# Two of the seven products of layer 1's gated FFN change places in each tile

### Which function is being tuned?

```python
D_MODEL, D_FF = 1024, 2816

def swiglu(h, w_gate, w_up, w_down):
    return (jax.nn.silu(h @ w_gate) * (h @ w_up)) @ w_down

    # at the end of each layer
    h = rmsnorm(x, p["norm_ffn"]) * (1.0 + sc2) + sh2
    x = x + g2 * swiglu(h, p["w_gate"], p["w_up"], p["w_down"])
```

### Which lines change?

P7, which opens bank W, now comes first in a pair, and P6, which is added in Y, second; P5, also into Y, follows it at once. The waits go with their products: that for W's bank comes first, and that for the seed in Y before P6. ScalarE's two copies change places in the same way, and stay on either side of the high parts of the weights' blocks between them. The two lists that number the semaphores' values follow.

```diff
-            PARTS_MADE += [(i, "P6"), (i, "P7"), (i, "P5"), (i, "P2"), (i, "P3")]
+            PARTS_MADE += [(i, "P7"), (i, "P6"), (i, "P5"), (i, "P2"), (i, "P3")]
...
-        BY_ACT = [(i, name) for i in range(N_PAIRS) for name in ("seed", "U2", "P7", "C11", "C12")]
+        BY_ACT = [(i, name) for i in range(N_PAIRS) for name in ("seed", "P7", "U2", "C11", "C12")]
...
-                    eng.wait_ge(S["bank_by_act"], act_at[i, "seed"])
-                    product(Y_, "S2", "T2", False)
                     if i >= 2:
                         eng.wait_ge(S["bank_by_dve"], dve_at[i - 2, "C21"])
                     if n < 2:
                         eng.wait_ge(S[f"acc_free{r0 ^ i % 2}"], pe.now(f"acc_free{r0 ^ i % 2}"))
                     product(W_, "S3", "T3", True)
+                    eng.wait_ge(S["bank_by_act"], act_at[i, "seed"])
+                    product(Y_, "S2", "T2", False)
                     eng.wait_ge(S["bank_by_act"], act_at[i, "U2"])
                     if i == 0:
                         eng.wait_ge(S["h_ready"], pe.next("h_ready"))
                     product(Y_, "S1", "T1", False)
...
-                        eng.wait_ge(S["part_made"], part_at[i, "P6"])
-                        act(z2[:, i % 2, :], YB[i % 2], ACT.Copy).then_inc(S["bank_by_act"], ac.up("bank_by_act"))
+                        eng.wait_ge(S["part_made"], part_at[i, "P7"])
+                        act(halves_of(c2)[1], WB[i % 2], ACT.Copy).then_inc(S["bank_by_act"], ac.up("bank_by_act"))
                         if n < fast - 1:
                             a11(i + 1)
                         high_of("A22", block(slot_of(i), 1), i, "P4")
-                        eng.wait_ge(S["part_made"], part_at[i, "P7"])
-                        act(halves_of(c2)[1], WB[i % 2], ACT.Copy).then_inc(S["bank_by_act"], ac.up("bank_by_act"))
+                        eng.wait_ge(S["part_made"], part_at[i, "P6"])
+                        act(z2[:, i % 2, :], YB[i % 2], ACT.Copy).then_inc(S["bank_by_act"], ac.up("bank_by_act"))
```

### Where does the old version spend its time?

How to read it: one execution, slowest core, us unless ns; L and a number is a source line. 1 busy time by engine, 2 the same in 40 slices (tenths; PEclk the granted TensorE clock), 3 DMA queues, 4 the chain that set the end, 5 groups by cost and what they waited for, 6 DMA issues and landing times.

```text
span 1985.2 us, 31713 instructions
## 1 busy us (share of the span) xinstructions
PE 1901.7 (96%) x12738; PEld 1784.1 (90%) x12738; DVE 1310.7 (66%) x2092; ACT 628.9 (32%) x888; POOL 62.4 (3%) x96
## 2 busy tenths in 40 slices
PE   6999977999999999998999999999999999999998
PEld 4998756989999999997899889899898999999997
DVE  5977656787747765776646646646648856566666
ACT  2325743232212211223332332332322523342343
POOL 0001020000000000001010010010002000000000
PEclk8999989999999999999999999999999999999999
DMA  8521044324443443423122122222212132232221
GB/s 291 165 67 43 1 149 110 110 63 128 152 123 113 142 128 107 138 75 116 64 74 86 64 74 82 68 74 70 80 37 70 43 97 72 66 105 66 85 68 72
DMA packets 209453, 185.46 MB, mean 93 GB/s; under 512 B 10865, under 2 KB 190513, under 8 KB 209329
## 3 DMA queue, kind: packets, MB, share of 16 engines
q1 hardware_dynamic: 205408, 172.27, 28.3%
q0 software_dynamic: 3616, 11.29, 1.7%
q10 hardware_dynamic: 305, 0.10, 0.0%
HBM read 176.42 MB, written 7.21 MB: 93 GB/s over the span
## 4 chain that ended last, share of the span: by engine, by line
PE 82%; DVE 12%; ACT 3%; issue 2%; DMA 1%; DVEq 0%; SPq 0%; ACTq 0%
PE acc L660 47%; PE mix L1142 8%; PE acc L1255 4%; PE acc L1142 3%; PE acc L1286 2%; PE acc L1302 2%; PE acc L1165 2%; DVE tbuf L2065 2%; DVE h_lo L2015 1%; PE mix L1275 1%; PE mix L751 1%; PE mix L1255 1%; DVE w_lo L1927 1%; PE mix L887 1%; DVE xT L2039 1%
## 5 line engine op out<-in xcount | busy, mean ns | idle before, releaser
L660 PE MATMUL acc<-h_hi,w_hi 128*128 128x320 f32 x1504 | 349.3, 314 | 10.0 <-issue 3.7
L660 PE MATMUL acc<-h_lo,w_hi 128*128 128x320 f32 x1504 | 345.8, 311 | 4.6 <-DVE h_lo L2015 4.4
L660 PE MATMUL acc<-h_hi,w_lo 128*128 128x320 f32 x1504 | 344.7, 311 | 0.0
L1365 ACT ACTIVATE w_hi<-raw 128x2048 fp32r<-128x2048 f32 x80 | 153.0, 1914 | 406.8 <-PE acc L660 395.9
L1927 DVE TENSOR_TENSOR w_lo<-raw,w_hi 128x2048 fp32r<-128x2048 f32 x80 | 183.3, 2291 | 132.6 <-ACT w_hi L1365 129.6
L660 PEld LDWEIGHTS acc<-h_hi,w_hi 128*128 128x128 f32 x1504 | 252.2, 190 | 15.1 <-issue 11.7
L660 PEld LDWEIGHTS acc<-h_lo,w_hi 128*128 128x128 f32 x1504 | 253.0, 189 | 7.1 <-DVE h_lo L2015 6.6
L660 PEld LDWEIGHTS acc<-h_hi,w_lo 128*128 128x128 f32 x1504 | 253.6, 189 | 0.0
L2039 DVE SCALAR_TENSOR_TENSOR xT<-acc,mod,xT 128x128 f32<-128x128 f32 x336 | 127.0, 434 | 135.0 <-PE acc L660 125.2
L2065 DVE SCALAR_TENSOR_TENSOR tbuf<-ada_raw,scond,tbuf 128x256 f32<-128x256 f32 x392 | 172.7, 482 | 7.0
L660 PE MATMUL acc<-gq,w_hi 128*128 128x320 f32 x528 | 100.7, 309 | 2.1 <-DVEq L2042 2.1
(11 more groups left out here) (435 smaller groups left out, 3798.1 us busy)
## 6 DMA issues: line engine op xcount, KB each, us to landing
ada_raw<-in_l_w_ada_dram SPq DMA_DIRECT2D x68, 512.0 KB, 4.7
raw<-in_l_w_in_dram SPq DMA_DIRECT2D x64, 512.0 KB, 4.5
raw<-in_l_w_gate_dram SPq DMA_DIRECT2D x44, 512.0 KB, 5.2
raw<-in_l_w_up_dram SPq DMA_DIRECT2D x44, 512.0 KB, 5.1
raw<-in_l_w_down_dram SPq DMA_DIRECT2D x32, 512.0 KB, 4.8
raw<-in_l_w_out_dram SPq DMA_DIRECT2D x24, 512.0 KB, 4.5
raw<-in_l_w_ada_dram SPq DMA_DIRECT2D x18, 512.0 KB, 4.7
raw<-in_l_w_down_dram SPq DMA_DIRECT2D x16, 384.0 KB, 3.7
```

The costliest lines, as they stand in the source:

```text
L660: last = mm(acc[:, 2 * r + b, 0:HALF], w[:, k * cols + col:k * cols + col + P], x[:, k, b * HALF:(b + 1) * HALF], start=(k == 0 and n == 0 ...
L1365: act(w_hi[s][:, :], raw[s][:, :], ACT.Copy).then_inc(S[f"w_hi{s}"], ac.up(f"w_hi{s}"))
```

### What were the times without the change?

| What | Value |
|---|---|
| time, median of 3 runs | 1982.63 us (1981.86 to 1986.05) |
| profiled execution, its own time | 1986.79 us |
| its span | 1985.2 us |
| TensorE busy in the span | 1901.7 us, 96% |
| 1558 to 1950 us (pairs and their down products): TensorE busy | 384.44 of 392.00 us, granted clock 1.00 |
| the same stretch: VectorE, ScalarE busy | 253.42 us, 146.45 us |
| copies of Y (line 1770), of W (line 1775) | 20 each, median 432 ns, 439 ns |
| what waits for the copies of W | nothing |

### What was expected?

The prediction took TensorE as the stage's bound; 15.0 us over 19 pairs, plus the first pair's loss growing from 0.55 to about 1.85 us, made 16.3 us more and a forecast of 1999 us, between 1994 and 2003.

### What happened to the run time?

The edit cost 0.84% of the run time.

| | before | after |
|---|---|---|
| time, median of 4 runs | 1984.34 us (1981.86 to 1988.89) | 2003.99 us (2002.26 to 2006.03) |
| profiled execution, its own time | 1986.79 us | 2004.54 us |
| its span | 1985.2 us | 2003.0 us |
| TensorE busy | 1901.7 us, 96% | 1906.2 us, 95% |
| VectorE, ScalarE busy | 1310.7 us, 628.9 us | 1310.6 us, 629.1 us |

The ratio is 1.0084 (95% interval 1.0068 to 1.01): the change makes the kernel slower, by some 16.7 us on the median before. The two medians lie further apart, by 19.7 us (0.99%). Of the 17.8 us between their spans 1.9 us lie ahead of the first pair, where nothing was changed, and 15.8 us in the stage.

The account below looks back on a forecast made before the run.

Parts of the forecast that it names:

- The main cause: In each pair P5 directly follows P6 into the same bank, putting Y's copy on TensorE's path: 15.0 us over 19 pairs.
- What bounds the stage: TensorE bounds the stage of the pairs, busy 384.4 of 392.0 us, with only 0.8 us waiting for Y's copy.
- The size of a stall: Between P6's last matmul and P5's second: 1.08 us where an unbroken stream takes 0.29, a loss of 0.79 us a pair.
- The first pair: ScalarE is late there, with W's copy and two block copies before Y's; loss grows from 0.55 to about 1.85 us.
- Nothing gained: In the pairs' new order nothing is saved, since the seed and W's bank were never waited for.
- The other side: Stall only takes up slack of another engine's later chain; saved 0.8 us counts: 1981.8 us; within 0.2% had chance 0.04.

### Why was the prediction right?

The forecast was 1999 us, 16 us above the kernel before; measured was a ratio of 1.0084 (1.0068 to 1.01), which on the 1982.63 us that the forecast started from is 1999.3 us. The median itself, 2003.99 us, lies 1 us above the stated range of 1994 to 2003: the kernel before came out 1.7 us slower over four runs than over the three of the forecast, and 1.9 us of the difference between the two profiles lie ahead of the first pair, where nothing was changed. So the close agreement of the whole times is in part luck; the mechanism and its size are judged by the stage of the pairs, from the first pair's first product to the last pair's last one, where the forecast of 16.3 us met 15.8 us.

**The main cause.** The change makes the kernel slower because two products that write the same accumulation bank, P6 and P5, now follow each other with a copy of the bank due between them. TensorE stands still for that copy in each of 20 pairs: it loses 0.79 us in a middle pair, and the stage of 379.9 us takes 15.8 us more. With P5 and the later product P3 moved to a bank that was free, so that nothing waits for the copy (this leaves a sum out of half of the features' values), and the rest in the places of the change, the stage took 379.9 us again. So the new places of product P7 and of ScalarE's copies cost nothing by themselves.

**What bounds the stage.** The prediction took TensorE as the bound, from its busy time of 384.4 of 392.0 us and 0.8 us of waits for the copy (matmuls and weight loads both counted). That held: all but 0.7 us of the stalls went into the stage's time, and what took up these is told below.

**The size of a stall.** It was put together as 0.34 us from the product's last start to the copy's, 0.43 us of copy, 0.06 us to the next matmul and 0.25 us until the second, less 0.29 us of an unbroken stream: 0.79 us. The changed kernel shows 0.34, 0.44 with 0.05 behind it, and 0.25, so 0.79 us. Copying the bank twice added 0.47 us to each wait, so the copy's length is on the path. With ScalarE in the old order and P7 split around P6, leaving three matmuls (0.44 us) of P7 between P6 and P5 left 0.36 us of loss in a pair, and 6.9 us over the stage; leaving six (0.88 us) left none. All three come out as the same sum has it.

**The first pair.** ScalarE comes to the first of the 20 pairs late, and the prediction let the loss grow from 0.55 to about 1.85 us, since the copy of W and the high parts of two blocks now stand ahead of the copy of Y. It is 1.92 us.

**Nothing gained.** The product P7 now waits for its bank W first, and P6 after it for the copy that starts bank Y. Neither had been waited for, so nothing was expected from their new order, and nothing came of it. One small term was left out. In the first pair of the kernel before, P3, a later product into bank Y, came too early for VectorE, which still read there (start us, duration us):

```profile
1567.27 0.31 PE L1142 MATMUL mix<-h_lo,w_hi 128*128 128x320 f32 x1
...
1568.03 0.39 PE L1142 MATMUL mix<-h_hi,w_hi 128*128 128x320 f32 x1 [0.44 <-DVE c L2536]
...
1568.25 0.31 PE L1142 MATMUL mix<-h_hi,w_lo 128*128 128x320 f32 x1
```

Counted from start to start as above, it lost 1568.25 - 1567.27 - 0.29 = 0.69 us. The changed kernel has no such wait: TensorE comes to this product later there, after the longer stall for the copy, and VectorE is done by then. The prediction's sum with the first pair as measured and with this one is 15.0 us for 19 pairs, 1.4 us for the first and 0.7 us less, in all 15.7 us, against 15.8 us.

**The other side.** That the stall only takes up slack of a later chain was named as the strongest way to no loss. It would have shown as waits of TensorE elsewhere that shrink. Only the 0.7 us in the first pair did; the waits for the low parts of the weights of the down products, which follow every four pairs, stood at 10.7 us before and after (matmuls and weight loads counted together).

The wait itself can be covered but not left out, since the copy has to hold the sum as it is before P5 adds to it. The Trainium skill, page "PSUM — Partial Sum Buffer", section "Terms", adds that a write by TensorE while ScalarE reads the same bank and quadrant of its partitions is an error of the chip; no run here shows that. The Trainium skill, page "ScalarE: Activation LUTs", section "What ACT_TABLE_LOAD costs", gives 186 ns and 0.833 ns an element for an instruction with immediate scale and bias. Worked out from the page's figures for 320 elements this is an estimate of 0.45 us for the copy; the trace has 0.41 to 0.44 us, close to it, and the measurement decides.

### What carries over to other kernels?

Where two products write one accumulation bank and something must read it between them, put work on another bank between the two, at least as long as the stall that it is to cover: here 0.79 us, so that six matmuls of 128 x 320 (0.88 us) were enough and three (0.44 us) were not. A copy that nobody waits for in a profile can be free only because of what stands behind it, as here; its price was read ahead of the change from the rows of the copy itself and from one place where it did come late. On the engine that bounded the stage that price counted once for each pair, in full: 19 times 0.79 us and 1.4 us for the first pair make 16.4 us, and the stage grew by 15.8 us, since the first pair also saved a wait of 0.7 us for VectorE.

### What did the runs show of the hardware?

A stall of TensorE may cost more than its own length. In the changed kernel with ScalarE's copy made twice the first pair's stall was the longest, 2.12 us by its bracket, and about 1.1 us after it the matmuls went from 0.147 to 0.267 us from start to start, for some 3.4 us, and then back:

```profile
1570.92 0.41 PE L1142 MATMUL mix<-t_hi,w_hi 128*128 128x320 f32 x1 [2.12 <-ACT z L1777]
...
1572.54 0.47 PE L1142 MATMUL mix<-t_hi,w_hi 128*128 128x320 f32 x1
1572.81 0.47 PE L1142 MATMUL mix<-t_hi,w_lo 128*128 128x320 f32 x1
```

320 columns in 0.267 us are the lower of TensorE's two levels, 1.2 GHz. The busy times by stretch show a granted clock of 0.85 there (stretch, us, busy us and instructions of TensorE's matmuls, its weight loads, VectorE, ScalarE and GpSimd, then the granted clock, the DMA share and GB/s):

```profile
1565.00:1575.00 10.00, 7.88 (x45) 7.62 (x45) 7.73 (x10) 4.75 (x9) 0.00 (x0) 0.85 0.10 28
```

The same stretch of the changed kernel, with a stall of 1.65 us by its bracket, kept 1.00:

```profile
1565.00:1575.00 10.00, 8.35 (x57) 8.08 (x57) 8.76 (x12) 4.85 (x10) 0.00 (x0) 1.00 0.38 106
```

The 13 steps between the starts at 1572.05 and 1575.47 us took 3.42 us, where 13 x 0.147 = 1.91 us are usual: 1.5 us, which with the 9.4 us of the second copies is 10.9 us, against 10.8 us that the stage grew by over the change with one copy. This was seen once, in one profile: that the stall brought the clock down is read from the order of events, and whether every stall of that length does it was not tried. The short stalls did not: over 1558 to 1970 us of the changed kernel, with 0.79 us lost in each of 19 pairs, the granted clock was 1.00.

Weight loads overlap the matmul before them in an unbroken stream, but not across this wait. In a middle pair of the changed kernel the load for the matmul of 1757.68 us starts at 1757.53 us, beside the matmul before; after the copy the load and the matmul of P5 both start at 1758.80 us. The Trainium skill, page "TensorE: Matmul & The Clock Gate", section "Step-by-step: what each phase is for", says that the queue pulls weight loads ahead of running matmuls; the trace agrees within the stream, and shows that this wait for ScalarE held the load as well as the matmul.
